# Reordering the front of a streaming-encoder step: value projection first, score transposes split around a projection, narrower waits

## The edit

- Group 0's values are projected first, then q, then k; the weight loads are put in that order. The forget-logit products go between the value products of the same token tile and reduction step, into another PSUM bank. `wfl` is loaded from ACT's queue and no longer from SP's, with its own semaphore. PE starts on the values of tile 0 after two of the three tiles are transposed; the third is transposed after it.
- In both loops `values` and the two prompt banks (`turn_prompt`) come right after `scores`; a projection (or a piece of `project_out`, or a memory-key product) follows, then the two sample banks (`turn_sample`). `turn_cache` runs one step earlier.
- Both memory tiles are transposed and scaled in step 2 of the second loop. `project_memory_values(0)` moves into step 5.
- `project_out` waits only for the half of `w_out` that it reads.
- One of the two `keep_warm` products before the list of rows is dropped.

Lines taken out and put in (context left out):

```diff
-    a += [("q", 0, m) for m in range(M4)] + [("fl",)] + [("k", 0, m) for m in range(M4)] + [("v", 0, n) for n in range(TILES)]
+    a += [("v", 0, n) for n in range(TILES)] + [("q", 0, m) for m in range(M4)] + [("k", 0, m) for m in range(M4)]
...
+        if s >= 2:
+            a += [("o", 0, s - 2)]
...
-        if s >= 2:
-            a += [("o", 0, s - 2)]
...
-            t += [("turn", 0, s - 1, x) for x in range(4)] + [("cache", 1, s - 1)]
+            t += [("turn", 0, s - 1, x) for x in range(4)]
+        if s < PAIRS:
+            t += [("cache", 1, s)]
...
-        a += [("out", 0, x) for x in ([0, 2], [1, 3], [4], [], [], [])[s]]
-        if s == 2:
-            t += [("mem", 0, half) for half in range(2)]
-        if s == 3:
-            t += [("mem", 1, half) for half in range(2)]
-        a += [("ck", x) for x in ([], [], [], [0, 1], [2, 3], [])[s]]
+        a += [("out", 0, x) for x in ([0], [1], [4], [], [], [])[s]] + [("ck", x) for x in ([], [], [], [0], [2], [])[s]]
+        a += [("cv", 0)] if s == STEPS - 1 else []
...
+        a += [("out", 0, x) for x in ([2], [3], [], [], [], [])[s]] + [("ck", x) for x in ([], [], [], [1], [3], [])[s]]
...
-            t += [("turn", 1, s - 1, x) for x in range(4)]
+            t += [("turn", 1, s - 1, x) for x in range(2)]
+        if s == 2:
+            t += [("mem", b, half) for b in range(MB) for half in range(2)]
+        if 1 <= s <= PAIRS:
+            t += [("turn", 1, s - 1, x) for x in range(2, 4)]
...
-    a += [("cv", 0), ("ssq", 1)] + [("out", 1, x) for x in (4, 0, 1, 2, 3)] + [("cv", 1)]
+    a += [("ssq", 1)] + [("out", 1, x) for x in (4, 0, 1, 2, 3)] + [("cv", 1)]
...
+        wfl_in = sem("wfl_in")
+        fl_ready = sem("fl_ready")
+        fl_copied = sem("fl_copied")
...
-        front_weights = [cols(w_in, 0), cols(w_in, 1), cols(w_in, 2), cols(w_in, 3), cols(w_in, 4), cols(w_in, 5),
+        front_weights = [cols(w_in, 2), cols(w_in, 0), cols(w_in, 1), cols(w_in, 3), cols(w_in, 4), cols(w_in, 5),
...
-        last_use = [("q", 0, 3), ("k", 0, 3), ("v", 0, 2), ("q", 1, 3), ("k", 1, 3), ("v", 1, 2),
+        last_use = [("v", 0, 2), ("q", 0, 3), ("k", 0, 3), ("q", 1, 3), ("k", 1, 3), ("v", 1, 2),
...
-        J_Q, J_K, J_V, J_CK, J_CV, J_WOUT, J_CQ, J_CO = 0, 1, 2, 6, 7, 8, 10, 11
+        J_Q, J_K, J_V = [1, 3], [2, 4], [0, 5]
+        J_CK, J_CV, J_WOUT, J_CQ, J_CO = 6, 7, 8, 10, 11
...
-                             (wfl[:, :, :], w_in[:, :, 6 * W:6 * W + HEADS]),
...
+            act.dma_start(wfl[:, :, :], w_in[:, :, 6 * W:6 * W + HEADS]).then_inc(wfl_in, 16)
...
-            for x in range(M4):
+            for x in range(2 * M4, 2 * M4 + TILES):
...
-            evacuate(("fl",), flx[:, 0:16], a_bank("fl")[:, 0:16], last=False)
-            evacuate(("fl",), flx[0:64, 16:24], a_bank("fl")[0:64, 16:24])
+            act.wait_ge(fl_ready, 1)
+            act.activation(flx[:, 0:16], pS[1][:, 0:16], ACT.Copy)
+            act.activation(flx[0:64, 16:24], pS[1][0:64, 16:24], ACT.Copy).then_inc(fl_copied, 1)
+            project(0, 0)
...
-            for x in range(M4, 2 * M4 + TILES):
+            for x in range(1, 2 * M4):
...
+                if s >= 2:
+                    squares(0, s - 2)
...
-                if s >= 2:
-                    squares(0, s - 2)
...
+                if s == 4:
+                    evacuate_memory_keys(2)
+                if s == 5:
+                    evacuate_memory_values(0)
+                if s >= 2:
+                    squares(1, s - 2)
+                if s == 3:
...
-                    evacuate_memory_keys(2)
...
-                if s >= 2:
-                    squares(1, s - 2)
...
-            evacuate_memory_values(0)
...
-                    by_weights(("q", g, x), weights(J_Q + 3 * g), hT, NTOK, x)
+                    by_weights(("q", g, x), weights(J_Q[g]), hT, NTOK, x)
...
-                    by_weights(("k", g, x - M4), weights(J_K + 3 * g), hT, NTOK, x - M4)
+                    by_weights(("k", g, x - M4), weights(J_K[g]), hT, NTOK, x - M4)
...
-                    by_tokens(("v", g, t), lambda c: hT[:, c, OFF[t]:OFF[t] + P], weights(J_V + 3 * g), C, slice(0, 512), P)
+                    w = weights(J_V[g])
+                    bank = take_a("v", g, t)
+                    for c in range(C):
+                        tile = hT[:, c, OFF[t]:OFF[t] + P]
+                        if g == 0:
+                            mm(pS[1][:, HEADS * t:HEADS * (t + 1)], tile, wfl[:, c, :], start=c == 0, stop=c == C - 1)
+                        last = mm(bank[:, :], tile, w[:, c, :], start=c == 0, stop=c == C - 1)
+                    last.then_inc(a_ready, 1)
...
-                    w = weights(J_V + 3 * g)
+                    w = weights(J_V[g])
...
+                        tile = hT[:, c, NP_TOK:NTOK]
+                        if g == 0:
+                            fl = mm(pS[1][0:NS_TOK, 2 * HEADS:3 * HEADS], tile, wfl[:, c, :], start=c == 0, stop=c == C - 1)
...
-                            last = mm(bank[half * NS_TOK:(half + 1) * NS_TOK, 0:256], hT[:, c, NP_TOK:NTOK],
+                            last = mm(bank[half * NS_TOK:(half + 1) * NS_TOK, 0:256], tile,
...
+                    if g == 0:
+                        fl.then_inc(fl_ready, 1)
...
-            def turn(g, m):
+            def turn_prompt(g, m):
...
+
+            def turn_sample(g, m):
...
-                w = [weights(J_WOUT), weights(J_WOUT + 1)]
...
-                    by_tokens(("out", g, x), lambda c: og[:, M4 * g + c, OFF[t]:OFF[t] + P], w[x % 2][:, M4 * g:M4 * (g + 1), :], M4, slice(0, 512), P)
+                    w = weights(J_WOUT + x % 2)
+                    by_tokens(("out", g, x), lambda c: og[:, M4 * g + c, OFF[t]:OFF[t] + P], w[:, M4 * g:M4 * (g + 1), :], M4, slice(0, 512), P)
...
+                w = [weights(J_WOUT), weights(J_WOUT + 1)]
...
-            for t in range(TILES):
-                transpose_norm(N_MIX + t, "x", t, ROWS[t])
+            transpose_norm(N_MIX, "x", 0, P)
+            transpose_norm(N_MIX + 1, "x", 1, P)
+            pe.wait_ge(wfl_in, 16)
...
-            for x in range(M4):
-                project(0, x)
-            pe.wait_ge(small_in, SMALL)
-            bank = take_a("fl")
-            for t in range(TILES):
-                for c in range(C):
-                    last = mm(bank[0:ROWS[t], 8 * t:8 * t + 8], hT[:, c, OFF[t]:OFF[t] + ROWS[t]], wfl[:, c, :],
-                              start=c == 0, stop=c == C - 1)
-            last.then_inc(a_ready, 1)
-            for x in range(M4, 2 * M4 + TILES):
+                project(0, 2 * M4 + t)
+                if t == 0:
+                    transpose_norm(N_MIX + 2, "x", 2, NS_TOK)
+            for x in range(2 * M4):
...
-                if s < STEPS - 1:
-                    project(1, 2 * s + 1)
...
-                    turn(0, s - 1)
-                    if s == 1:
+                    turn_prompt(0, s - 1)
+                if s < STEPS - 1:
+                    project(1, 2 * s + 1)
+                if 1 <= s <= PAIRS:
+                    turn_sample(0, s - 1)
+                if s < PAIRS:
+                    if s == 0:
...
-                    turn_cache(1, s - 1)
+                    turn_cache(1, s)
...
-                    transpose_norm(N_MEM + 1, "mem", 1, P)
...
+                if s == 5:
+                    project_memory_values(0)
...
+                if s >= 2:
+                    if s == 2:
+                        pe.wait_ge(vc_in[1], 16)
+                    values(1, s - 2)
+                if 1 <= s <= PAIRS:
+                    turn_prompt(1, s - 1)
...
+                    transpose_norm(N_MEM + 1, "mem", 1, P)
...
-                if s >= 2:
-                    if s == 2:
-                        pe.wait_ge(vc_in[1], 16)
-                    values(1, s - 2)
...
-                    turn(1, s - 1)
+                    turn_sample(1, s - 1)
...
-            project_memory_values(0)
...
-            keep_warm(pS[0], 2)
+            keep_warm(pS[0], 1)
...
-            def turned(g, m):
+            def turned(g, m, parts):
...
-                for x in range(4):
+                for x in parts:
...
-            a_in(dve, "fl")
-            dve.wait_ge(a_used[A[("fl",)] % 2], A[("fl",)] // 2 + 1)
+            dve.wait_ge(fl_copied, 1)
...
-                    turned(0, s - 1)
-                    to_cols(("cache", 1, s - 1), kcT[1][:, :, (s - 1) * P:s * P])
+                    turned(0, s - 1, range(4))
+                if s < PAIRS:
+                    to_cols(("cache", 1, s), kcT[1][:, :, s * P:(s + 1) * P])
...
-                if s == 3:
-                    norm("mem", 1, P, memT, P, 2)
...
+                if s >= 2:
+                    outputs(1, s - 2)
+                if 1 <= s <= PAIRS:
+                    turned(1, s - 1, range(2))
...
-                if s >= 2:
-                    outputs(1, s - 2)
+                    norm("mem", 1, P, memT, P, 2)
...
```

(5 more changed lines are left out.)

## What the kernel has to compute

```
h = rmsnorm(x);  z = h @ w_in        # fox q,k,v | band q,k,v | 8 forget logits
group 0 (fox):  8 heads x 64, causal, bias = cumulative sum of log_sigmoid(logits); sample tokens also see 512 cached keys
group 1 (band): 8 heads x 64, chunk band, clipped relative-position bias; sample tokens also see 512 cached keys
x += concat(rmsnorm(o_fox), rmsnorm(o_band)) @ w_out
x += cross attention (4 heads x 128) into 256 memory tokens
x += mixture of experts: top 1 of 4 groups, top 2 of 8 gated experts in it (32 experts, 1024 -> 512 -> 1024)
y = rmsnorm(x)
```

## Baseline

| what | value |
|---|---|
| median of 3 runs | 932.31 us (932.17 to 932.36) |
| profiled execution | 933.53 us, its span 931.7 us |
| PE busy | 776.2 us (83%) |
| DVE / ACT / POOL busy | 191.4 / 116.7 / 123.9 us |
| TensorE granted clock, mean | 0.924 |
| HBM read / written | 249.37 / 24.97 MB |
| chain that ended last | PE 53%, DMA 34%, DVE 5% |

### Its profile

How to read it: one execution, slowest core, us unless ns; L and a number is a source line. 1 busy time by engine, 2 the same in 40 slices (tenths; PEclk the granted TensorE clock), 3 DMA queues, 4 the chain that set the end, 5 groups by cost and what they waited for, 6 DMA issues and landing times.

```text
span 931.7 us, 11609 instructions
## 1 busy us (share of the span) xinstructions
PE 776.2 (83%) x4652; PEld 463.7 (50%) x4652; DVE 191.4 (21%) x482; ACT 116.7 (13%) x279; POOL 123.9 (13%) x220
## 2 busy tenths in 40 slices
PE   5999999698889999889878797878888788888840
PEld 4756655445654655545544454444545454545420
DVE  2002332225232062411110101010100110101114
ACT  3101311014112042000000000000000000000001
POOL 2100000100001001232111212121111211111123
PEclk9899999989899999789999899999999998999975
DMA  8946952330056434508999999999999999999814
GB/s 247 376 150 225 327 182 91 113 124 1 2 191 253 151 113 160 191 19 340 403 415 422 403 417 414 409 411 387 419 404 421 415 417 416 415 413 418 365 50 129
DMA packets 71599, 261.27 MB, mean 280 GB/s; under 512 B 14055, under 2 KB 30463, under 8 KB 62960
## 3 DMA queue, kind: packets, MB, share of 16 engines
q1 hardware_dynamic: 63232, 244.57, 67.3%
q0 software_dynamic: 8192, 16.27, 5.2%
q10 hardware_dynamic: 144, 0.00, 0.0%
HBM read 249.37 MB, written 24.97 MB: 294 GB/s over the span
## 4 chain that ended last, share of the span: by engine, by line
PE 53%; DMA 34%; DVE 5%; issue 3%; ACT 1%; POOL 1%; SPq 1%; ACTq 0%; POOLq 0%; DVEq 0%
DMA ring<-in_w_exp_gate 32%; PE pA L1048 12%; PE pA L1054 10%; PE pA L1448 10%; PE pS L1468 7%; PE pTr L1041 1%; DMA zone<-y_d,slot 1%; PE pS L1125 1%; PE pS L1104 1%; DVE zone L1853 1%; PE pA L1356 1%; PE pA L1201 1%; PE pA L1071 1%; PE pS L1118 1%; PE pS L1456 1%
## 5 line engine op out<-in xcount | busy, mean ns | idle before, releaser
L1448 PE MATMUL pA<-ring,zone 128*64 128x256 f32 x1984 | 256.3, 417 | 53.4 <-DMA ring<-in_w_exp_gate 53.4
L1448 PEld LDWEIGHTS pA<-ring,zone 128*64 128x64 f32 x1984 | 160.9, 151 | 146.9 <-DMA ring<-in_w_exp_gate 57.2
L1468 PE MATMUL pS<-ring,zone 128*64 128x512 f32 x512 | 117.0, 598 | 21.6 <-DVE zone L1853 21.6
L1048 PE MATMUL pA<-hT,ring 128*128 128x320 f32 x320 | 92.5, 449 | 2.3 <-DVE hT L1541 2.0
L1468 PEld LDWEIGHTS pS<-ring,zone 128*64 128x64 f32 x512 | 37.2, 137 | 80.8 <-issue 77.8
L1048 PEld LDWEIGHTS pA<-hT,ring 128*128 128x128 f32 x320 | 62.4, 198 | 28.0 <-issue 3.1
L968 ACT ACTIVATE zone<-pS 128x512 f32<-128x512 f32 x32 | 19.1, 597 | 370.8 <-PE pS L1468 370.8
L1842 DVE TENSOR_TENSOR zone<-zone,pA 128x256 f32<-128x256 f32 x32 | 13.5, 422 | 252.0 <-ACT zone L961 252.0
L697 POOL COPY idx_cur<-srow 64x1 uint32 (+1 forms) x32 | 5.7, 178 | 336.3 <-PE pTr L1433 334.8
L1853 DVE COPY zone<-pS 128x256 f32<-128x256 f32 x32 | 13.6, 425 | 178.9 <-PE pS L1456 178.9
L1054 PE MATMUL pA<-ring,hT 128*128 128x512 f32 (+1 forms) x112 | 49.9, 604 | 0.0
(11 more groups left out here) (265 smaller groups left out, 648.1 us busy)
## 6 DMA issues: line engine op xcount, KB each, us to landing
ring<-in_w_exp_down SPq DMA_DIRECT2D x32, 2048.0 KB, 17.1
ring<-in_w_exp_up SPq DMA_DIRECT2D x31, 2048.0 KB, 23.9
ring<-in_w_exp_gate SPq DMA_DIRECT2D x31, 2048.0 KB, 20.9
ring<-in_w_in SPq DMA_DIRECT2D x6, 2048.0 KB, 14.3
y_d<-zeros SPq DMA_DIRECT2D x1, 8192.0 KB, 43.7
ring<-in_w_out SPq DMA_DIRECT2D x2, 2048.0 KB, 9.4
ring<-in_w_ck SPq DMA_DIRECT2D x1, 2048.0 KB, 17.2
ring<-in_w_cv SPq DMA_DIRECT2D x1, 2048.0 KB, 21.2
```

The lines of the kernel that those rows point to most:

```text
L1048: last = mm(bank[:, 0:n], w[:, c, m * P:(m + 1) * P], xT[:, c, 0:n], start=c == 0, stop=c == C - 1)
L1448: last = mm(pA[b][half * SLOTS:(half + 1) * SLOTS, x * HF:(x + 1) * HF], xeT[:, b, c, :], w[:, c, half * HF:(half + 1) * HF], start=c == 0 ...
L1468: last = mm(pS[b][half * SLOTS:(half + 1) * SLOTS, 0:512], aT[:, b, f % 2, (f // 2) * SLOTS:(f // 2 + 1) * SLOTS], w[:, f, half * 512:(hal ...
```

## Expected

The experts' weight stream was taken to start only when PE is through the front, so front savings shorten the end. Terms 0.1 + 3.4 + 10.0 + 8.6 + 6.9 + 1.5 = 30.5 off 932.3 gave 902, range 896.5 to 911.

## Measured

The edit saved 3.5% of the run time.

The changed kernel takes 900.09 us (median of 4 runs, 898.42 to 900.54) where the kernel before takes 932.25 us beside it: a ratio of 0.9654, with a 95% interval of 0.9631 to 0.9678. Run once more, later, it took 900.76 us (896.27 to 901.47, 6 runs) against 931.48, ratio 0.9664 [0.9636, 0.9692]. So 32.2 and 30.7 us are gone, where 30.5 was summed. The profiled execution took 900.24 us, with a span of 898.5.

What follows compares the result with a forecast made beforehand.

Steps and rivals of the forecast that it cites:

- Start, 0.1: At the start, first products at 12.84 and not 14.14, with the third tile's transposes now after: gain 0.1 us.
- Logits and keys, 3.4: In the front, logit passes spread between value products gain 2.1 us and the keys' lost clock returns 1.3: together 3.4.
- Both loops' waits, the cache wait and the clock, 10.0: 6.8 us of sample-bank waits in both loops, 0.7 before `turn_cache` and 2.5 of first-loop clock are won: 10.0.
- Half of `w_out`, 8.6: At the first `project_out`, the 6.4 us wait and 2.2 us of half clock behind it go: 8.6.
- Memory rows, 6.9: In the second loop, 3.5 us of memory-key wait, 2.3 of clock and 1.1 before `values` go: 6.9.
- The rule weighed ahead: Transposes do not count as busy for the clock like products, so the memory step's 16 in a row would stay slow.
- `keep_warm`, 1.5: Before the list of rows, one product less lets the list start at 385.9 and not 387.48: 1.5 us.
- (a): Waits go but the clock does not come back in the two loops, or all four places: 906.6 to 910.1; chance 0.27.
- (b): More than the sum: logits hide wholly behind the values and the loop's clock wins 0.9 us more: 896.7; chance 0.14.
- (c): No change, since the weight stream sets the end by itself: 932.3; chance 0.02.
- (d): Slower: the softmax chain becomes the bound and `scores` stalls for each pair: 933.8 or 941.8; chance 0.03.

Runs made afterwards that it cites:

- the old front: The changed kernel with queries first, a block of 48 logit passes, then keys and values, and `wfl` on SP's queue, all three tiles transposed ahead: 903.38 us.
- the logits apart: The changed kernel, values still first, but with the logit products in a block of their own behind the values: 901.05 us.
- the narrow wait alone: The kernel before with one change, each output-projection piece waiting only for the half of `w_out` it reads: 920.02 us beside 931.89.
- the turn in one piece: The changed kernel with prompt and sample banks turned together behind the projection in both loops, the cache turn still early: 910.65 us.
- the late tile: The changed kernel with the second memory tile transposed at the head of step 3 and scaled behind `normalize` again: 905.07 us.
- the last kernel above: The changed kernel with two unread products before the first transposes and two `keep_warm` products before the list of rows: 898.45 us.

## Review

### Why the prediction was right, by its own steps

**Start, 0.1.** The first product starts at 13.42 and not at 12.84: the first weights land later, and PE waits 0.90 us for them. With 1.0 us of the third tile's transposes behind it, this is a loss of some 0.3 us, not a gain of 0.1. The chain of waits and the DMA issues of the first 3 us show the two loads (start us, us; then us to landing):
```profile
2.35 10.94 DMA ring<-in_w_in
```
```profile
wfl<-in_w_in ACTq DMA_DIRECT2D x1, 32.0 KB, 6.4
```
The weights are issued when they were and land at 13.29. `wfl` took 6.4 us to land from ACT's queue (4.1 from SP's) and was not waited for. No delay of the weights by its pieces shows: they take 10.8 us to land in the kernel with the old front, which loads `wfl` from SP's queue, and 10.6 to 11.3 us in the eleven traces that load it from ACT's.

**Logits and keys, 3.4.** 3.4 by the logits apart at equal pace, 2.3 to 3.3 by the runs of the old front. Right, and by the clock, as reckoned: the passes themselves cost the same in between (24 x (1.08 - 0.89) = 4.6 us) as in a block at full clock (4.2 in the forecast, 4.66 in the trace of the old front). That the profiled pair shows 1.1 in this stretch is the slow start: 3.6 us in that execution of the changed kernel, and 1.7 in that of the kernel before (queries 19.16 us, 17.46 us in the trace of the narrow wait alone).

**Both loops' waits, the cache wait and the clock, 10.0.** 12.5 by the runs, and by the traces 9.3 in the first loop and 4.9 in the second. The mechanism stands: with the banks parted by a projection the waits are gone, and the first loop takes the same 89.72 us in eight traces with the split turn and the early cache turn. The term was too small by 2.5 to 4. Clock, 3.3 in place of 2.5: my allowance for idle time was not needed. The waits cost more than their idle time: in the first loop with the turn in one piece 3.8 us of turn waits and none of the clock make 5.1 us; in the second, 5.5 us of waits against 1.7 make 4.9 and not 3.8. Part of the rest shows in the rows: in the split turn the projection starts 0.17 us before the modelled end of the transposes ahead of it (139.50 + 0.88 against 140.21), and before a wait nothing overlaps. The cause that I gave for the clock, transposes parted by a projection, fits every trace with the split turn; the one trace in which it held without that leaves a second cause, or chance, open.

**Half of `w_out`, 8.6.** 8.7 by the runs, 9.2 by the rows. Right in both of its parts.

**Memory rows, 6.9.** 5.0 by the runs, and 6.2 for the wait and the product's clock by the rows, where 5.8 was summed for these two. Right. The rule weighed ahead, the Trainium skill's TensorE: Matmul & The Clock Gate, Part 4: PE-mode transpose, by which this step would have stayed slow, does not show: the row 204.00:212.00 has 16 memory transposes and a granted clock of 1.00, although PE does nothing but transposes and waits from 206.07 to 211.99; the loop with the turn in one piece holds 1.00 too. The fall to 0.72 in the run with the late tile follows 4.03 us of idle time.

**`keep_warm`, 1.5.** Wrong: nothing, by 898.23 with two products against 900.09 and 900.76 with one. I read 3.49 us from a stretch at a granted clock of 0.55 (383.99 to 387.41) and took it for the price. At full pace, as in the narrow wait alone and in the run with two products, the four passes take 1.98 us and end with DVE's selection, so a product less wins nothing; only where they run slowly does it win 1.4. And the step left out what the products are for: with one of them the passes behind the list are slow.

**Rivals.** (a) fell: the clock came back in all four places. (b) was not it either: the logits do not hide (the pairs of value passes come every 1.08 us with them, and 7.10 / 8 = 0.89 without). (c) fell: the end moved by as much as the front. (d) fell: `scores` waits for ACT in no row.

By the runs the terms are 8.7 + 12.5 + 5.0 + 3.3 - 1.9 = 27.6 of 32.2. With some 3 us on each difference the rest is not resolved; part of it may be that one edit undone by itself leaves the others to hold the clock. By the rows they are 9.2 + 14.2 + 6.4 + 1.1 = 30.9, and with the 2.1 us before the list and 0.3 behind it 33.3 of the 33.2 us of span. The earlier place of the memory values was not undone by itself. That the sum of 30.5 came within 2 us is luck in part: the loops' term was too small by more than `keep_warm`'s was too large.

### What to carry to other kernels

Count a wait of TensorE twice: its idle time, and the slow pace of what follows it (2.3 us after 6.9 idle, 2.2 after 4.0). Before pricing an instruction from a row, look whether the row ran at full pace, and what its engine would wait for if it were gone. Where two edits serve the same end, undo each and both, and take more than one trace of each: alone each looked like its waits, together they showed the clock, but the same loop lost its clock at different steps in different executions.

### What the runs showed of the hardware

The first products of an execution run at about half the pace for 0 to 6.4 us, and this differs between executions of one program: cached keys at 71.00 or 74.59 us, after 0.9 to 1.0 us of idle time in both. The granted clock of these two does not tell:
```profile
13.50:20.20 6.70, 6.70 (x14) 3.60 (x15) 0.00 (x0) 0.00 (x0) 0.00 (x0) 1.00 0.97 255
```
```profile
13.50:20.20 6.70, 6.70 (x26) 3.82 (x26) 0.00 (x0) 0.00 (x0) 0.00 (x0) 1.00 0.97 253
```
These are the windows of the first execution (14 passes) and of the second (26), both at 1.00. But in the trace of the last kernel above the same pace (1.97 us for two passes of 512 columns) stands beside a granted clock of 0.50:
```profile
14.00:16.00 2.00, 2.00 (x5) 1.10 (x4) 0.00 (x0) 0.00 (x0) 0.00 (x0) 0.50 1.05 388
```
In the kernel before, the slow first queries stand beside 0.50 as well (16.00 to 18.00). So the slow pace has the size of the lower clock level, and at the start the clock column shows it in some traces and leaves it out in others; the count of passes shows it in all. The Trainium skill, TensorE: Matmul & The Clock Gate, Part 1: The HAM clock gate, says that the number of slow products at a kernel's start differs from run to run; these executions agree (three pairs of slow passes of 512 columns, and none). What decides it was not found. It makes 3.6 of the 4.1 us between the spans of the two profiled executions of the changed kernel (898.5 and 894.4).
